# Prompt attention in the order of four, three, two, one key blocks, with a quarter of the output projection inside its last block

**Profiler page.** The page is one execution under the profiler, slowest core; times in us unless marked ns, Lnnn a source line. Parts: engine busy times, 40 slices in busy tenths (PEclk is TensorE's granted clock), DMA queues, the critical chain, the costliest instruction groups (busy, mean ns, idle before and its releaser), DMA issues.

```text
span 1221.0 us, 20126 instructions
## 1 busy us (share of the span) xinstructions
PE 1120.1 (92%) x8142; PEld 847.6 (69%) x8142; DVE 540.4 (44%) x1178; ACT 320.6 (26%) x664; POOL 115.3 (9%) x123
## 2 busy tenths in 40 slices
PE   6999999999999999999399999999999999999940
PEld 6877666665876888888287766666578678888830
DVE  0347357677247211111574726767725541111128
ACT  1232475243211111111121336814331111111110
POOL 0000011122002200000300000113200230000030
PEclk9999979999999999999699999999999999999975
DMA  9692052367505899998740003425651289999853
GB/s 340 206 356 63 22 166 89 109 215 247 203 1 209 274 371 364 364 371 304 276 143 29 1 10 98 144 87 190 242 221 58 79 301 351 368 362 366 323 201 117
DMA packets 72165, 251.52 MB, mean 206 GB/s; under 512 B 9392, under 2 KB 27676, under 8 KB 60828
## 3 DMA queue, kind: packets, MB, share of 16 engines
q1 hardware_dynamic: 55804, 189.40, 43.0%
q0 software_dynamic: 16288, 61.09, 14.9%
HBM read 201.77 MB, written 52.49 MB: 208 GB/s over the span
## 4 chain that ended last, share of the span: by engine, by line
PE 83%; DVE 7%; DMA 5%; ACT 2%; issue 2%; POOL 0%; SPq 0%; DVEq 0%; ACTq 0%
PE PS L1949 19%; PE PS L1552 13%; PE PS L1956 9%; PE PS L1831 6%; PE PS L1714 4%; PE PS L1502 4%; PE PS L1644 3%; PE PS L1749 3%; PE PS L1941 2%; DMA ring<-in_cache,idx_i 2%; PE PS L1603 2%; PE PS L1664 2%; PE PS L1691 2%; PE PS L1732 2%; PE PS L1885 1%
## 5 line engine op out<-in xcount | busy, mean ns | idle before, releaser
L1949 PEld LDWEIGHTS PS<-arena,ring 128*128 128x128 f32 x2048 | 233.4, 192 | 17.1 <-issue 17.1
L1949 PE MATMUL PS<-arena,ring 128*128 128x128 f32 x2048 | 234.1, 275 | 1.8 <-DVE arena L1398 1.7
L1552 PE MATMUL PS<-xt_mem,ring 128*128 128x288 f32 x640 | 157.6, 407 | 0.0
L1552 PEld LDWEIGHTS PS<-xt_mem,ring 128*128 128x128 f32 x640 | 120.8, 190 | 35.9 <-issue 3.2
L1956 PE MATMUL PS<-ring,arena 128*128 128x512 f32 x256 | 114.8, 592 | 0.0
L1421 DVE TENSOR_TENSOR arena<-arena,PS 128x256 f32<-128x256 f32 x32 | 13.5, 421 | 219.2 <-ACT arena L899 219.2
L615 POOL DMA_INDIRECT ring<-in_cache,idx_i x48 | 45.5, 948 | 455.5 <-PE PS L1552 262.9
L1165 DVE STREAM_TRANSPOSE arena<-ring 128x1280 f32<-128x1280 f32 x48 | 70.4, 1494 | 29.8 <-DMA ring<-in_cache,idx_i 25.6
L899 ACT ACTIVATE arena<-PS 128x256 f32<-128x256 f32 x32 | 12.3, 383 | 260.2 <-PE PS L1949 260.2
L1956 PEld LDWEIGHTS PS<-ring,arena 128*128 128x128 f32 x256 | 46.4, 191 | 46.9 <-issue 46.9
L1427 DVE COPY arena<-PS 128x512 f32<-128x512 f32 x32 | 22.1, 691 | 88.7 <-PE PS L1956 88.7
(11 more groups left out here) (331 smaller groups left out, 1566.3 us busy)
## 6 DMA issues: line engine op xcount, KB each, us to landing
ring<-in_w_gate SPq DMA_DIRECT2D x32, 1024.0 KB, 6.9
ring<-in_w_up SPq DMA_DIRECT2D x32, 1024.0 KB, 9.1
ring<-in_w_down SPq DMA_DIRECT2D x32, 1024.0 KB, 8.6
ys<-arena SPq DMA_DIRECT2D x32, 512.0 KB, 8.9
arena<-xs SPq DMA_DIRECT2D x30, 512.0 KB, 9.2
ring<-in_w_in SPq DMA_DIRECT2D x12, 1024.0 KB, 12.5
xs<-zero SPq DMA_DIRECT2D x1, 12288.0 KB, 41.6
ys<-zero SPq DMA_DIRECT2D x1, 4096.0 KB, 51.4
```

What stands on the lines that cost most here:

```text
L1552: ins = pe.matmul(PS[:, bank, 0:n], w[:, c, P * j:P * j + P], xT[:, c, lo:lo + n], start=(c == 0), stop=(c == KC - 1))
L1949: ins = pe.matmul(PS[:, 2 + q, C * n:C * n + C], w[:, c, P * (n % 2):P * (n % 2) + P], XET[:, q, c, :], start=(c == 0), stop=(c == KC - 1))
```

**Starting point.**

| quantity | value |
|---|---|
| median of 3 runs | 1232.85 us (1225.66 to 1234.56) |
| the profiled execution: time, span | 1222.81 us, 1221.0 us |
| mean granted TensorE clock of the profiled execution | 0.966 of full speed |
| TensorE matmul busy | 1120.1 us (92%) |
| TensorE weight load busy | 847.6 us (69%) |
| VectorE, ScalarE, GpSimd busy | 540.4 us (44%), 320.6 us (26%), 115.3 us (9%) |
| chain that ended last: TensorE, VectorE, DMA | 83%, 7%, 5% of the span |

**Reference program.**

```python
def causal_block_attend(q_lat, q_rope, ckv, kr, pos):
    # query blocks of 128: each attends to the keys up to its own position
    q_b = q_lat.reshape(bsz, nb, qb, h, r).swapaxes(0, 1)
    ...
    o = lax.map(lambda a: mla_attend(a[0], a[1], ckv, kr, a[2], pos), (q_b, r_b, p_b))

y = jnp.einsum('btm,md->btd', jnp.concatenate([ya, yb, yc], axis=-1), w_out)
...
xp = layer_norm(ALPHA * xp + yp, ln_mix_g[l], ln_mix_b[l])
```

**Change tried.** The blocks go 3, 2, 1, 0. The banks of PSUM that hold a block's output, the counts that the copies wait for and the places of the copies of the decode queries (ql_copy, qr_copy) follow the new order. The first quarter of the projection of tile 3, whose attention is now done first, goes as one k-step of 8 into each of the last 8 steps, in bank 7; tile 2 stands around the last weighing step, tile 1 behind it, and tile 0 alone between score_new and score_d(1). score_new, which also writes bank 7, waits for the residual of tiles 2 and 3.

```diff
+        BLOCKS = [3, 2, 1, 0]
+        PAIR_AT = [(qb, j) for qb in BLOCKS for j in range(4)]
+        O_BANK = {qb: 5 + k % 2 for k, qb in enumerate(BLOCKS)}
+        LAST_PAIR = {qb: max(k for k in range(16) if PAIR_AT[k][0] == qb) for qb in BLOCKS}
+        DONE = sorted(BLOCKS, key=lambda qb: LAST_PAIR[qb])
+
+        def block_head(i):
+            qb, j = PAIR_AT[i // 2]
+            return qb, 2 * j + i % 2
+
+        def o_copied(qb):
+            return DONE.index(qb) + 1
...
                 for i in range(4 * NH):
-                    qb, h = i // NH, i % NH
+                    qb, h = block_head(i)
...
-                    if h == 5 and qb > 0:
-                        ot_copy(qb - 1)
-                    if i == 2:
+                    for qb in DONE[:3]:
+                        if i == 2 * LAST_PAIR[qb] + 7:
+                            ot_copy(qb)
+                    if i == 9:
                         ql_copy()
-                    if i == 3:
+                    if i == 11:
                         qr_copy()
...
-                    dve.scalar_tensor_tensor(out=X[:, 2 * k:2 * k + 2, 0:256], in0=X[:, 2 * k:2 * k + 2, 0:256], scalar=ALPHA,
-                                             in1=v3(PS[:, 5 - k, :], 2), op0=ALU.mult, op1=ALU.add).then_inc(y0_taken, 1)
+                    two = (X[:, 2:4, 0:256], X[:, 0:2, 0:256])[k]
+                    dve.scalar_tensor_tensor(out=two, in0=two, scalar=ALPHA, in1=v3(PS[:, (7, 5)[k], :], 2), op0=ALU.mult, op1=ALU.add
+                                             ).then_inc(y0_taken, 1)
...
+                def mix_first(t, steps=range(KC)):
+
+                    for c in steps:
+                        if c == 4:
+                            pe.wait_ge(ot_taken, count(l, ot_taken, o_copied(t)))
+                        ins = pe.matmul(PS[:, 5 + 2 * (t // 2), 256 * (t % 2):256 * (t % 2) + 256], catT[:, c, cols(t)], v3(w_outs[0], KC)[:, c, :],
+                                        start=(c == 0), stop=(c == KC - 1))
+                    return ins
+
                 for i in range(4 * NH):
                     if i + 3 < 4 * NH:
                         scores(i + 3)
                     turn_p(i)
                     if i % 2 == 0 and i >= 2:
                         weigh_two(i // 2 - 1)
-                pe.wait_ge(ring_loaded[5], loaded(l, 5, 1))
-                pe.wait_ge(ot_taken, count(l, ot_taken, 3))
-                mix_first(0, range(4))
+                    if i == 24:
+                        pe.wait_ge(ring_loaded[5], loaded(l, 5, 1))
+                        pe.wait_ge(ql_taken, count(l, ql_taken, 1))
+                    if i >= 24:
+                        mix_first(3, [i - 24])
+                mix_first(2, range(2))
                 weigh_two(2 * NH - 1)
-                mix_first(0, range(4, KC))
+                mix_first(2, range(2, KC)).then_inc(y0_made, 1)
+                pe.wait_ge(ot_taken, count(l, ot_taken, o_copied(1)))
                 mix_first(1)
...
                 def score_new():
-                    pe.wait_ge(ql_taken, count(l, ql_taken, 1))
+                    pe.wait_ge(y0_taken, count(l, y0_taken, 1))
...
                 score_d(0)
                 score_new()
-                pe.wait_ge(ot_taken, count(l, ot_taken, 4))
-                mix_first(2)
-                mix_first(3)
+                mix_first(0).then_inc(y0_made, 1)
```

More of the change, by code:

```diff
@@ L775, in ot_copy @@
                 def ot_copy(qb):
-                    act.wait_ge(pv_made, count(l, pv_made, 4 * qb + 4))
-                    act.activation(catT[:, 4:8, P * qb:P * qb + P], v3(PS[:, 5 + qb % 2, :], 4), ACT.Copy).then_inc(ot_taken, 1)
+                    act.wait_ge(pv_made, count(l, pv_made, LAST_PAIR[qb] + 1))
+                    act.activation(catT[:, 4:8, P * qb:P * qb + P], v3(PS[:, O_BANK[qb], :], 4), ACT.Copy).then_inc(ot_taken, 1)
                 def p_scale(i):
-                    qb, h = i // NH, i % NH
+                    qb, h = block_head(i)
                     act.wait_ge(rl_ready, count(l, rl_ready, i + 1))
@@ L803, in _ @@
                         p_scale(i - 1)
-                    if h == 5 and qb > 0:
-                        ot_copy(qb - 1)
-                    if i == 2:
+                    for qb in DONE[:3]:
+                        if i == 2 * LAST_PAIR[qb] + 7:
+                            ot_copy(qb)
+                    if i == 9:
                         ql_copy()
-                    if i == 3:
+                    if i == 11:
                         qr_copy()
                 p_scale(4 * NH - 1)
-                ot_copy(3)
+                ot_copy(DONE[3])
                 def exp_d(n):
@@ L1129, in pt_copy @@
                 def pt_copy(i):
-                    n = i // NH + 1
+                    n = block_head(i)[0] + 1
                     dve.wait_ge(pt_made, count(l, pt_made, i + 1))
@@ L1650, in turn_p @@
                         pe.wait_ge(pt_taken, count(l, pt_taken, i - 1))
-                    for j in range(i // NH + 1):
+                    for j in range(block_head(i)[0] + 1):
                         ins = pe.transpose(PS[:, 3 + i % 2, P * j:P * j + P], SP2[:, i % 5, P * j:P * j + P], ident)
@@ L1655, in weigh_two @@
                 def weigh_two(k):
-                    qb, j = k // 4, k % 4
-                    if j == 0 and qb >= 2:
-                        pe.wait_ge(ot_taken, count(l, ot_taken, qb - 1))
+                    qb, j = PAIR_AT[k]
+                    if j == 0 and qb in (1, 0):
+                        pe.wait_ge(ot_taken, count(l, ot_taken, o_copied(qb + 2)))
                     pe.wait_ge(pt_taken, count(l, pt_taken, 2 * k + 2))
@@ L1663, in weigh_two @@
                             h = 2 * j + q
-                            ins = pe.matmul(PS[64 * q:64 * q + 64, 5 + qb % 2, P * j:P * j + P], V[:, b, VH * h:VH * h + VH],
+                            ins = pe.matmul(PS[64 * q:64 * q + 64, O_BANK[qb], P * j:P * j + P], V[:, b, VH * h:VH * h + VH],
                                             PT2[:, 2 * (k % 2) + q, P * b:P * b + P], start=(b == 0), stop=(b == qb))
```

**Outcome.** Run time went down by 1.0%.

| | before | after |
|---|---|---|
| median of 4 executions each | 1229.26 us (1222.83 to 1234.56) | 1218.05 us (1215.24 to 1219.80) |
| ratio | | 0.9898, 95% interval 0.9863 to 0.9933 |
| the profiled execution: time, span | 1222.81 us, 1221.0 us | 1219.80 us, 1218.0 us |
| mean granted clock of the profiled execution | 0.966 | 0.967 |
| TensorE matmul busy | 1120.1 us | 1118.5 us |

The account below looks back on a forecast made before the run. TensorE was taken to bound the kernel where the change acts. The terms, -5.4 - 2 x 0.54 - 2 x 0.51 + 2 x 0.2 = -7.1 us, led from 1232.85 to about 1226 us, range 1214 to 1235 us.

Parts of the forecast that it names:

- the theory: Start of prompt attention: the one-key block with its waits makes the clock fall in most executions; the new order removes that.
- TensorE bounds the stretch: Prompt attention, both layers: TensorE has next to no idle time, so reordering pays only by removing waits or slow clock.
- The fall of the clock: Layer 0 attention, after the one-key block: clock at 0.50; putting the four-key block first saves 5.4 us.
- The wait at the start: One-key block: TensorE waits for ScalarE's scaling of a short row; removing this saves 0.54 us in each layer.
- the waits go with the order: Attention start: with the four-key block first, three matmuls queue ahead of ScalarE, so the 0.54 us wait per layer goes.
- the projection between these steps, and behind them: Last, one-key block: one projection matmul per step covers its short chain; 28 instead of 24 instructions follow the last weighing.
- The end: Around decode scores: more projection covers the 0.51 us wait for VectorE's transposes; 0.2 us given back before the second scores, per layer.
- The way to the other side: Last two blocks: thinner matmuls slow the clock over projection and decode scores, both layers, costing 5.4 us net; about 1236 us.
- The chances: Whole kernel: faster by over 1% has chance 0.2, within 1% 0.76, slower by over 1% 0.04.

**Why the prediction was right in its direction and its cause, and short in its size.**

The change took the kernel from 1229.26 to 1218.05 us, ratio 0.9898 (0.9863 to 0.9933), and again to a ratio of 0.9902 (0.9865 to 0.9938) in a second comparison. The prediction was 7.1 us faster.

The main cause of the measured outcome is TensorE's clock at the start of the prompt attention. The kernel before began there with the one-key block: short matmuls, and TensorE waiting 0.54 and 0.35 us for ScalarE's scaling. Behind these waits the granted clock fell to 0.50 (1.2 of 2.4 GHz) for 10 to 14 us in three of the four layers of two profiles of before, and in both layers of a kernel that kept this start and only spread the projection. It fell there in none of the ten layers of the kernels without these waits at the start: the change (two profiles), the new order with the projection left outside the last block, and two kernels in the old order with three extra, useless matmuls in the waits. Three extra matmuls at the start, with all else as before, took the kernel from a median of 1232.75 us to 1221.60 us, ratio 0.9919 (0.9889 to 0.9948).

The executions that were not profiled say the same: the median of their mean granted clocks was 0.958 in 25 executions of the kernel before and 0.960 in 19 more, 0.969 in 10 with the filled start, and 0.969 in 8 of the change.

The stretch from the first scores to the first decode weighing, in us, by the traces:

| kernel | layer 0 | layer 1 | falls of the clock in it |
|---|---|---|---|
| before, first profile | 79.64 | 75.91 | start of layer 0; a short one in the projection of layer 1 |
| before, second profile | 80.73 | 80.60 | start of both layers; a short one in the projection of each |
| spread projection alone | 77.76 | 78.22 | start of both layers |
| before with the start filled | 74.22 | 74.22 | none |
| spread projection and filled start | 73.51 | 73.51 | none |
| new order, projection outside the last block | 75.66 | 74.09 | a short one in layer 0, behind the last block |
| the change, first profile | 72.20 | 73.68 | a short one in layer 1, in the projection |
| the change, second profile | 72.19 | 73.68 | a short one in layer 1, in the projection |

The four layers of before average 79.22 us and the four of the change 72.94 us, so two layers give 12.6 us, against 11.2 us measured first and 12.1 us by the second ratio. Without any fall the two kernels stand at 74.2 and 72.2 us: 2 x 2.0 = 4.0 us are waits, and 8.6 us clock. Of these 8.6 us, about 7.5 us are the falls at the start; the rest are short falls in the projection behind the new scores, three in four layers of before and two in four of the change, which neither the prediction nor the theory has.

- **That TensorE bounds the stretch, so that only waits and slow clock can be gained, held.** In the change TensorE was busy 20.00 of 20.00 us from 155 to 175 us and 29.57 of 30.00 us from 775 to 805 us (second profile), and every gain that was found is one of the two.
- **The fall of the clock was predicted as 5.4 us, in layer 0 only. This is the term that was mis-sized.** The size of one fall was about right: the five falls at the start cost 5.4, 4.8, 4.7, 4.7 and 4.2 us beside the same stretch without them. But it was counted once because one trace showed it once. The second profile of before had it in both layers, and by the averages above the clock is worth 8.6 us. That the one fall belonged to the start and not to one execution was inferred from a single layer, while the other layer had the same waits and none; the inference came out true, with some luck.
- **The wait at the start was predicted as 0.54 us per layer; it was 1.3 us.** A second wait of 0.35 us was left out of the sum, and some 0.4 us, by an estimate, lay in gaps between short matmuls that the timeline doesn't list as idle: three extra matmuls, 1.3 us of work, lengthened nothing. The prediction put the wait down to the scaling of a short row. It left out that ScalarE had a copy of the decode queries to make ahead of each of the two late scalings (0.60 and 0.63 us), and that the change moves these copies out of the block.
- **That the waits go with the order was wrong as a mechanism.** The order moves them: with the new order and the projection outside the last block TensorE waited 0.23, 0.30, 0.34 and 0.35 us in and around that block, still 0.51 us before the decode scores, and the stretch was no shorter than before without its falls (74.09 against 74.2 us). It is the projection between these steps, and behind them, that takes all but the 0.23 us away, as the prediction also said: 74.09 to 72.20 us. Here the two halves of the change need each other.
- **The end was predicted as 0.51 us gained and 0.2 us given back, and came out about so.** The 0.51 us wait ahead of the first decode scores is gone, and the second ones wait about 0.13 us for VectorE's transposes. A wait of 0.22 us near the end of the four-key block also went and was not counted.
- **The way to the other side, a new fall over the thin last blocks, did not come with the change.** It did come, smaller, in one of two layers when the projection stayed outside the last block: 1.6 us.
- **The chances.** The measured ratio of 0.9898 lies just beyond 1% faster, to which the prediction gave 0.2; its range of 1214 to 1235 us holds the 1218.05 us.

The Trainium skill, in "TensorE: Matmul & The Clock Gate", section "A second HAM failure mode: psum-queue depth-cycling", tells of a bf16 kernel in which TensorE is idle for moments between groups of matmuls, often enough that its clock goes back and forth between the two levels. These traces agree in that the waits before the falls at the start were 0.54 us and less and no long idle time stood there; but here, with float32, the clock fell once and stayed down for 10 to 14 us.

What stays open: whether the waits or the short matmuls themselves draw the fall, since the filler changed both; how much of the start's cure is the new order and how much the moved copies of the queries, since every kernel with the new order has both and no run has the copies moved alone; why the kernel with only the projection spread had a higher clock in its executions than before (0.962 against 0.958, time ratio 0.9947) when its trace shows both falls at the start; and why the fall spared layer 1 once.

**What to carry to other kernels.**

Look at the granted clock of a stretch before its idle time: in this TensorE-bound kernel a thin part with a wait of half a microsecond cost ten times that wait behind it, and useless matmuls in its place were cheaper than the wait. When work comes in sizes, try the large pieces first, with independent matmuls beside the small ones; here reordering alone only moved their waits. Look also at what else the engine that TensorE waits for does in those steps: here a copy of 0.6 us that could stand elsewhere stood ahead of each wait. Two traces of a kernel with such a clock are two draws; count how often a fall stands at a place before its cost is put into a sum, and read the mean granted clock of every execution beside its time.

**What the runs showed of the hardware.**

- The fall at one place is neither certain nor chance. With the same instructions at the start and the same 0.54 us wait it came in five of six layers. In the second profile the first slow instructions stand right behind that wait (0.70 us at 161.30 us).
- A fall at the start of the attention lasted 10 to 14 us (161 to 175 us in the second profile of before) with TensorE shown as busy: 5.00 us of 5.00 from 165 to 170 us, at a granted clock of 0.50. Being busy again didn't bring the clock back at once.
- Short falls of a few microseconds also came where no kernel had been changed, at 385 and 945 us in the first profile of the change, and in the projection behind the many 64-column matmuls of the new scores: 16 instructions took 5.41 us in layer 1 and 3.72 us in layer 0 of that profile.
- The spread of the kernel before, 1220 to 1240 us in 25 executions, goes with its mean granted clock: 1220.40 us at 0.969, 1232.75 us at 0.958, 1238.29 us at 0.952.
